# A width-4 causal convolution as diagonal products on TensorE, in the first layer of a two-layer decoder step

### What does this kernel compute?

```python
def _causal_dwconv(x, buf, w, b):
    t = x.shape[1]
    xp = jnp.concatenate([buf.astype(x.dtype), x], axis=1)
    y = b + xp[:, 0:t] * w[0]
    for k in range(1, CONV_W):
        y = y + xp[:, k:k + t] * w[k]
    return y, xp[:, t:]

def _rg_lru(xc, h0, wa, ba, wx, bx, lam):
    n, t, _ = xc.shape
    xh = xc.reshape(n, t, H_B, BH_B)
    r = jax.nn.sigmoid(jnp.einsum('nthi,hij->nthj', xh, wa).reshape(n, t, D_B) + ba)
    i = jax.nn.sigmoid(jnp.einsum('nthi,hij->nthj', xh, wx).reshape(n, t, D_B) + bx)
    ...

# in the mixer of each layer
    proj = h @ w_in
    ua, va, xb, gb, uc, gl = jnp.split(proj, [o1, o2, o3, o4, o5], axis=-1)
    ...
    xc, conv_new = _causal_dwconv(xb, conv_buf, b_conv_w, b_conv_b)
    hs, h_last = _rg_lru(xc, lru_h, b_wa, b_ba, b_wx, b_bx, b_lam)
    yb = hs.astype(h.dtype) * jax.nn.gelu(gb)
    ys, s_re, s_im = _s5(uc, s5_re, s5_im, ...)
```

### What does the change do?

In layer 0 the convolution is made by TensorE: for each of the four feature tiles four float32 products with a 128x128 diagonal matrix of one tap's weights, read at four offsets of `xbuf` and accumulated in PSUM; the 256 prompt columns and the 64 sample columns are separate matmuls. ScalarE makes the 16 diagonal matrices by scaling the identity, after the va evictions and before `turn(0)`, and evicts the four results with the bias after the first ua projection. The four results take their turns in the ring of three PSUM banks of the projections. VectorE's slot 0 in layer 0 keeps only the low part of chunk 16. Layer 1 keeps the taps on ScalarE and VectorE.

```diff
@@ Plan.layer
                 self.step(l, 0, s - 8)
+            if l == 0 and s == 0:
+                for k in range(KB):
+                    a.take(("conv", l, k))
@@ build
+        flat_decay = decay[:, :, :].rearrange("p s c -> p (s c)")
+
+        def tap_diag(i, k):
+
+            at_ = KB * i + k
+            t, at_ = (mix, 52 + at_) if at_ < 10 else (accf, 6 + at_) if at_ < 14 else (flat_decay, at_ - 14)
+            return t[:, P * at_:P * at_ + P]
@@ ScalarE
+                if l == 0:
+                    for i in range(CONVW):
+                        for k in range(KB):
+                            act.activation(tap_diag(i, k), ident[:, :], ACT.Copy, scale=sm("conv_w", l, 4 * i + k))\
+                                .then_inc(diag_ready, 1)
+
                 def turn(h):
...
-                    if m:
+                    if l and m:
                         tap(m - 1)
...
-                tap(KB - 1)
+                if l:
+                    tap(KB - 1)
...
                         gate((s - 8) // 8, s % 8)
+                    if l == 0 and s == 0:
+                        for k in range(KB):
+                            act.activation(xc[:, k], evac(("conv", l, k), P, T), ACT.Identity, scale=1.0, bias=sm("conv_b", l, k))\
+                                .then_inc(a_free, 1)
@@ VectorE
                 def lru():
+                    if l == 0:
+                        dve.wait_ge(a_free, A.of[("conv", l, KB - 1)][1] + 1)
...
-                    if s == 0:
+                    if s == 0 and l == 0:
+                        split(l, 16)
+                    if s == 0 and l:
                         dve.wait_ge(a_free, A.of[("xb", l, 3)][1] + 1)
                         conv()
@@ TensorE
+                def conv():
+
+                    pe.wait_ge(diag_ready, CONVW * KB)
+                    pe.wait_ge(pads_ready, l + 1)
+                    pe.wait_ge(a_free, A.of[("xb", l, KB - 1)][1] + 1)
+                    segs = xbuf[:, :, 3 + SEQ:].rearrange("p k (b s) -> p k b s", s=SEG)
+                    for k in range(KB):
+                        out = a_take(("conv", l, k))
+                        for i in range(CONVW):
+                            pe.matmul(out[:, 0:SEQ], tap_diag(i, k), xbuf[:, k, i:i + SEQ], start=i == 0, stop=False)
+                            mm = pe.matmul(out[:, SEQ:T], tap_diag(i, k), segs[:, k, :, i:i + TS], start=False, stop=i == CONVW - 1)
+                        mm.then_inc(a_full, 1)
...
                         step(l, (s - 8) // 8, s % 8, *((ya_hi, ya_lo) if s < 16 else (yb_hi, yb_lo)))
+                    if l == 0 and s == 0:
+                        conv()
                     if s == 3:
-                        pe.wait_ge(xc_ready, l + 1)
+                        if l:
+                            pe.wait_ge(xc_ready, 1)
+                        else:
+                            pe.wait_ge(a_free, A.of[("conv", l, KB - 1)][1] + 1)
                         for g in range(8):
```

More of the change, by code:

```diff
@@ L509, in build @@
         pads_ready, tap_ready = sem("pads_ready"), sem("tap_ready")
-        xc_ready, xc_used = sem("xc_ready"), sem("xc_used")
+        xc_ready, xc_used, diag_ready = sem("xc_ready"), sem("xc_used"), sem("diag_ready")
         tanh_ready = sem("tanh_ready")
@@ L1576, in conv @@
                         s_out = xc[:, k, SEQ:T].rearrange("p (b s) -> p b s", s=TS)
-                        dve.wait_ge(tap_ready, KB * l + k + 1)
+                        dve.wait_ge(tap_ready, k + 1)
                         for i in range(1, CONVW):
```

### What did one profiled run look like?

One profiled execution on the slowest core, in us unless ns is written; L12 is line 12 of the kernel. 1 busy time (PEld: TensorE's weight loads), 2 busy tenths in 40 slices (PEclk: granted clock), 3 DMA queues, 4 the chain that ended last, 5 costly groups with the idle time before them and its releaser, 6 DMA issues.

```text
span 1356.4 us, 22526 instructions
## 1 busy us (share of the span) xinstructions
PE 1271.2 (94%) x8926; PEld 1235.1 (91%) x8926; DVE 962.9 (71%) x1208; ACT 684.3 (50%) x788; POOL 95.0 (7%) x163
## 2 busy tenths in 40 slices
PE   4979799999899999989989999989999999999995
PEld 3968799899899999979879989989999999999995
DVE  6998834466677667656682445658988888888886
ACT  4556223345443244346722334477667667666763
POOL 5202102000200000010210200000000000000000
PEclk8989899999999999989989999979999999999998
DMA  6333744345655456274374534548887987887981
GB/s 230 113 109 93 144 149 142 106 159 170 204 181 192 155 178 212 90 255 155 96 155 141 147 106 151 188 151 337 322 323 291 334 327 280 336 338 269 336 330 45
DMA packets 49418, 272.74 MB, mean 201 GB/s; under 512 B 6208, under 2 KB 6784, under 8 KB 36272
## 3 DMA queue, kind: packets, MB, share of 16 engines
q1 hardware_dynamic: 42048, 243.55, 50.9%
q0 software_dynamic: 6704, 25.33, 7.6%
q10 hardware_dynamic: 576, 2.62, 0.5%
HBM read 260.87 MB, written 10.60 MB: 200 GB/s over the span
## 4 chain that ended last, share of the span: by engine, by line
PE 69%; DVE 18%; issue 7%; ACT 5%; DMA 1%; POOL 0%; DVEq 0%; ACTq 0%; POOLq 0%
PE bank L2034 21%; PE bank L2036 20%; PE bank L2035 20%; DVE w_lo L1236 3%; DVE mw_lo L1242 2%; ACT mw_hi L875 2%; PE bank L2293 1%; PE bank L2025 1%; ACT w_hi L868 1%; DVE x L1928 1%; PE bank L2162 1%; PE s_bank L2162 1%; DMA small<-small_in 0%; DVE rs L1257 0%; PE s_bank L2104 0%
## 5 line engine op out<-in xcount | busy, mean ns | idle before, releaser
L1242 DVE TENSOR_TENSOR mw_lo<-mraw,mw_hi 128x2816 fp32r<-128x2816 f32 x96 | 295.9, 3089 | 41.2 <-ACT mw_hi L875 40.8
L875 ACT ACTIVATE mw_hi<-mraw 128x2816 fp32r<-128x2816 f32 x96 | 245.2, 2554 | 17.7 <-PE bank L2036 17.7
L2034 PE MATMUL bank<-hn_hi,w_hi 128*128 128x320 f32 x656 | 214.2, 327 | 27.0 <-DVE w_lo L1236 14.7
L1236 DVE TENSOR_TENSOR w_lo<-raw,w_hi 128x1024 fp32r<-128x1024 f32 x128 | 154.8, 1225 | 74.0 <-ACT w_hi L868 72.3
L2035 PE MATMUL bank<-hn_lo,w_hi 128*128 128x320 f32 x656 | 206.4, 315 | 0.0
L2036 PE MATMUL bank<-hn_hi,w_lo 128*128 128x320 f32 x656 | 206.2, 314 | 0.0
L2034 PE MATMUL bank<-mw_hi,x_hi 128*128 128x352 f32 x512 | 168.2, 329 | 4.6 <-DVE x_lo L1869 3.1
L2036 PE MATMUL bank<-mw_hi,x_lo 128*128 128x352 f32 x512 | 165.5, 323 | 0.0
L2035 PE MATMUL bank<-mw_lo,x_hi 128*128 128x352 f32 x512 | 164.8, 322 | 0.0
L868 ACT ACTIVATE w_hi<-raw 128x1024 fp32r<-128x1024 f32 x128 | 132.6, 1051 | 60.9 <-PE bank L2036 48.0
L2034 PEld LDWEIGHTS bank<-hn_hi,w_hi 128*128 128x128 f32 x656 | 126.4, 193 | 34.0 <-DVE w_lo L1236 17.7
(11 more groups left out here) (466 smaller groups left out, 2798.7 us busy)
## 6 DMA issues: line engine op xcount, KB each, us to landing
mraw<-w_moe_in SPq DMA_DIRECT2D x96, 1408.0 KB, 7.7
raw<-w_in_in SPq DMA_DIRECT2D x88, 512.0 KB, 4.1
uraw<-w_gu_in SPq DMA_DIRECT2D x44, 512.0 KB, 3.7
raw<-w_br_in SPq DMA_DIRECT2D x24, 512.0 KB, 3.8
uraw<-w_dn_in SPq DMA_DIRECT2D x16, 704.0 KB, 4.2
raw<-w_wo_in SPq DMA_DIRECT2D x16, 512.0 KB, 3.7
toep<-k_scratch POOLq DMA_DIRECT2D x16, 256.0 KB, 10.6
pl<-pl_in POOLq DMA_DIRECT2D x2, 1840.0 KB, 8.3
```

Source lines behind the costliest of these rows:

```text
L875: act.activation(mw_hi[c % MSPLIT][:, :], mraw[slot][:, :], ACT.Copy).then_inc(hi_ready, 1)
L1236: dve.tensor_tensor(w_lo[g % SPLIT][:, :], raw[slot][:, :], w_hi[g % SPLIT][:, :].bitcast(F32), ALU.subtract).then_inc(lo_ready, 1)
L1242: dve.tensor_tensor(mw_lo[c % MSPLIT][:, :], mraw[c % MRAW][:, :], mw_hi[c % MSPLIT][:, :].bitcast(F32), ALU.subtract).then_inc(lo_ready, 1)
L2034: pe.matmul(out, w_h[k], x_h[k], start=start and k == 0, stop=False)
```

### How long did it take before?

| | |
|---|---|
| median of 3 runs | 1361.65 us (1361.37 to 1362.87) |
| the profiled execution, its own time | 1358.44 us |
| its span in the trace | 1356.4 us |
| TensorE busy | 1271.2 us (94%) |
| VectorE busy | 962.9 us (71%) |
| ScalarE busy | 684.3 us (50%) |
| GpSimd busy | 95.0 us (7%) |
| the chain that ended last, by engine | TensorE 69%, VectorE 18%, issue 7%, ScalarE 5%, DMA 1% |
| mean granted TensorE clock | 0.973 of full |

### What did the forecast say?

Layer 0's chain of waits, mostly on VectorE, was taken as the bound. On TensorE +5.8 diagonals, +10.7 products, -7.3 idle filled, -1.5 another gap, -1.5 clock, -1 elsewhere made about +5 us: 1366.2 us, range 1361.0 to 1370.0.

### Did it help?

New time over old: 1.0123, so slower.

The kernel after takes 1376.85 us (median of 3, 1376.67 to 1382.68) against 1361.65: a ratio of 1.0123, 95% interval 1.0082 to 1.0165. It is 15.2 us slower, where 4.6 were forecast, and lies outside the range.

A forecast was written before the change was run, and what follows sets the result against it.

The forecast's parts named there:

- the last of the sum: End of the TensorE sum up to layer 0's small product: about +5 us, passed on to the end by DMA and scan.
- VectorE's relief: Layer 0, VectorE's chain before the output powers: the convolution's taps, 8.7 us, are removed.
- The diagonals: Layer 0, ScalarE: sixteen 128x128 scalings ahead of the eviction at 62.61, about 0.36 us each, 5.8 us added.
- The convolution's products: Layer 0, TensorE: 16 tap products of 320 columns, at least 9.1 us, about 10.7 with the short pieces.
- The second transposes of the input powers: Layer 0, TensorE: held by the next weight's low part, at about 102, they start near 105, not 95.6.
- Their wait of 5.98 us: TensorE's idle time before the second transposes, to be filled by tap products; part of 7.3 us idle filled in two gaps.
- The layer's net loss: Layer 0, TensorE up to the small product: all gains and losses together, about +5 us.
- The other side: Strongest other way: cheap scalings, products fit idle time, VectorE's 8.7 us of taps leave its chain; 1358 us; faster 0.12.

### Why was the prediction wrong?

The direction was right and the main cause was missed. The kernel became 15.2 us slower, and by far the most of it, 14.2 us between the traces, came because the convolution makes TensorE's program 130 instructions longer, and this moves the code of the expert loop, hundreds of microseconds later, to a place where its instructions are fetched again at each return to its head. With 130 instructions that do nothing put into the kernel before, and the convolution left on VectorE, it took 1377.0 us in place of 1360.6; with 126 put into the kernel after, which make 256 in all, it took 1364.6 in place of 1376.9.

- **The step that failed** is the last of the sum: layer 0's loss of about 5 us, "which the DMA and scan behind it pass on to the end". That loss was indeed passed on, but the sum had no term for the stages behind it, without a reason given; the expert loop there lost 14.2 us. The forecast counted what each engine executes and not how long its program becomes. The trace of the kernel before had the hint that could have raised the question, not the answer: a loop of 110 us on TensorE, and no instruction packet while it repeated.
- **How the 14.2 us come about.** At each of two returns to the loop's head TensorE stood still without waiting for any engine, for 1.55 and 2.54 us the first time, while instruction packets came in, and then ran at half clock for about 5 us. Together a passage took 7 us more (117.0 and 116.7 us against 109.7).
- **VectorE's relief** from the convolution's taps was real, 8.4 us of busy time (962.9 to 954.5), and bought nothing: in place of the taps it waited 4.64 and 4.22 us for weights that ScalarE had not yet rounded.
- **The diagonals**, the 16 scaled identities that ScalarE makes, were put at 5.8 us and took 4.67, as operations that overlap. But TensorE, idle for 4.74 us meanwhile, came back at half clock: 0.50 from 68 to 73 us, where it had 1.00 before. By the starts of the products that cost some 2.2 us, for which the sum had no term.
- **The convolution's products** on TensorE were put at 10.7 us and took 10.4. The second transposes of the input powers, held up by the convolution's evictions, were put at 105 and started at 104.9. Their wait of 5.98 us was counted as filled; 1.78 us of it stayed.
- **The layer's net loss** was put at 5 us. By the traces 4.2 us arrived at the experts, and with the loop put back in place the kernel was 4.0 us slower than the one before (1364.62 against 1360.63). So the sum for the stretch was right within a microsecond, in part by luck: the diagonals were put too high and the loss of clock behind them was left out.
- **What makes those 4.0 us** is in good part an order on ScalarE. With the next weight rounded ahead of the convolution's four evictions, the loop in place, the kernel took 1361.2 us, which is no difference from the one before (ratio 1.0002, 0.9992 to 1.0013). That is 3.4 us less than without the move. Between the traces of the two, the second transposes came 1.9 us sooner by the order itself and about 1 us by a clock that had risen sooner ahead of it, so not all of the 3.4 us is shown to be the order's. The diagonals' delay was still in that run; what the rest of the change gives and takes then cancels.
- **The other side**, that VectorE's saved taps would gain about 4 us down to 1358, did not come even so.

What is shown is that the place of the code decides: 130 instructions put ahead of the loop make the kernel before slow and 256 do not, with 18 more instruction packets in one case and 1 in the other. That the loop just fits a store of whole blocks in one place and not in the other is the likely reading and was argued, not measured. Each of the 61 packets of the kernel before holds 16.4 KB (1.00 MB / 61), and 9 more in a passage of the slow loop are 0.15 MB. The Trainium skill, page "Runtime: NRT & Kernel Launch", section "Instruction fetch mechanics", gives refills in blocks of 16 KiB, or 256 instructions, and 128 KiB of instruction memory for TensorE; the packets' size agrees, and so does the harmless step of 256. The same section says that a taken branch to a target outside a window of two pages forces a fetch; the kernel before branches back over a passage of 110 us, 1,635 TensorE instructions by the trace's records, without one packet, so for TensorE the trace shows more than that staying resident. At which places the loop is slow was not mapped.

### What carries over to other kernels?

A change to an engine's program ahead of a hardware loop can move the loop's code, and its cost then shows far from the change: compare the time of one passage of each loop, the gaps at its head that are put down to issue, and the instruction queue's packets, before anything else is explained. To separate it from the change itself, pad the old kernel by as many instructions as the change adds, and the new one to a whole block; here a change that seemed to cost 15 us cost 4 once padded, and nothing with one weight rounded sooner. When work moves off a busy engine, look at what the engine then waits for: here it waited for weights that another engine rounded behind the moved work.

### What did the runs show of the hardware?

- The head of a loop whose code had to be fetched again cost TensorE two gaps, 1.55 and 2.54 us (1.95 and 2.50 the second time), and then a granted clock of 0.50 for some 5 us after full clock until the gap. Behind an idle stretch of 4.74 us in layer 0 of the kernel after the clock fell from 1.00 to 0.50 in the same way.
- The same loop, some 110 us and 1,635 TensorE instructions long, ran its second and third passage with no instruction packet at all in the kernel before (none between 1006.7 and 1240.9 us).
- Instructions of two satisfied waits each, put ahead of TensorE's first product while it is idle, delayed that product by nothing when they were 65 (12.33 us against 12.46), and to 16.96 us when they were 128. As many again stood behind it.
